# The first projection of a hybrid S5/RG-LRU/mLSTM network: from float32 matmuls to three products of high and low parts

## Chip, core and metric

The kernel runs on one core of one Trainium2 chip. The metric is the device time of one launch in microseconds (us), the median of the runs.

## The reference, cut to what matters

Two layers work on 256 context and 1024 latent positions of width 1024. Layer 0 is the one that is changed: a normalised, modulated input is projected; the first 1024 columns of the projection are `u`, the input of the S5 scan.

```python
h_lat = rms_norm(x, norm_g[l]) * (1.0 + sc[:, None]) + sh[:, None]
h_ctx = rms_norm(ctx, norm_g[l]) * (1.0 + scc) + shc
...
def split_proj(h):
    return jnp.split(h @ w_in, [S5_WIDTH, 2 * S5_WIDTH, 2 * S5_WIDTH + RG_WIDTH], axis=-1)
u_c, gs_c, xr_c, gr_c = split_proj(h_ctx)
...
grp = lambda u: u.astype(jnp.float32).reshape(u.shape[0], u.shape[1], S5_GROUPS, S5_GROUP)
ys_c, ys_l = prefix_bidir(s5_scan, (grp(u_c),), (grp(u_l),), s5p(0), s5p(1))
```

## The kernel before, in words

Everything is held feature-major: a tile has 128 features on the partitions and the 1280 positions along them, and the input h is eight such tiles, called k. Five instruction streams (SyncE, TensorE, ScalarE, VectorE, GpSimd) are written out by hand and meet at semaphores; `past(name, n)` is the value that a wait wants. Each stream runs in its written order, so what stands behind a wait stands still.

Layer 0 begins with transposes of the input and the sum of its squares. `norm(0)` follows: ScalarE takes the root (L1272), VectorE forms a diagonal of the scales (L1804), TensorE spreads it over the partitions with six matmuls, and then, for each k, VectorE scales (L1820) and ScalarE adds the shift and writes `HT`, the full float32 input (L1281).

The projection of u has eight output tiles m. TensorE makes each of 8 k by 3 segments of positions (512, 512, 256) in float32 (L829). The weights of a tile (128x1024) come from memory into one of two places `Wv[:, s]`. ScalarE evicts each tile from PSUM (L1324) and stores it (L1327). Between some tiles TensorE transposes S5 parameters (L817, L833), which VectorE copies out and turns into tables, up to `s5_tables` (L1933).

Ahead of the evictions ScalarE waits for the whole input, issues seven loads of the S5 parameters (L1307), whose place is used by the norm until then, and does short steps on them in turn with VectorE (L1310 to L1318).

Behind the projection comes a loop over sixteen batches of four S5 groups. For each batch VectorE builds maps (L1956 to L1958), TensorE transposes them, GpSimd builds output maps in one of two buffers (L2551 to L2557), ScalarE stores these (L1345) and writes the scan's inputs (L1352). GpSimd may write a buffer again when its last store has landed, two batches later. The stage behind that (the RG-LRU projections) reads `HT` and begins when the loop has ended.

A later part of the kernel, the second layer's norm and input projection, already works with two parts of each value: ScalarE writes a high part in the format fp32r (L1281), VectorE the difference to the full value (`low_part`, L1795), and TensorE adds three products, high by high, high by low and low by high (`PARTS`). There, GpSimd splits the weights (L2637, L2640).

Of the kernel before, what the change touches and what calls it, by code (L numbers as in the profile page):

```python
# [15 lines left out]
F32 = mybir.dt.float32  # L16
# [5 lines left out]
P = 128  # L22
# [62 lines left out]
MID_SIGNALS = {"diag_ready": ("diag0", 1), "scale_row": ("scale0", 1), "sq_total": ("sq_sum", DT - 1), "sq_added": ("mod_row", 5), "ss_mm1": ("mod_cols", 1),  # L85
    "xcv_stored0": ("mod0_in2", 16), "z_stored0": ("mod0_in3", 16), "z_stored1": ("mod0_in4", 16),
    "gs_w0": ("u_w0", 64), "gs_w1": ("u_w1", 64), "glu_g0": ("rows_in", 16 * 15), "glu_g1": ("x_in", 16 * 5), "y_high": ("par_t", 3),
    "y_low": ("csig", 1), "ao_high": ("par_ready", 2), "ao_low": ("s5_nat", 1), "bo_high": ("s5_at", 1), "bo_low": ("s5_bct", 4),
# [11 lines left out]
def build(nc, A, out):  # L100
    with ExitStack() as ctx:
# [44 lines left out]
        HT = at(HTo, DT * TOK).rearrange("p (k t) -> p k t", k=DT)  # L146
# [117 lines left out]
        u_stage = at(YTo, 2 * TOK).rearrange("p (z s j) -> p z s j", z=2, s=T)  # L264
# [21 lines left out]
        sa = at(YTo + 4608, 384).rearrange("p (v r g) -> p v r g", v=3, r=2)  # L286
        tB = at(YTo + 2560, 2048).rearrange("p (r h g) -> p r h g", r=2, h=HC)
# [43 lines left out]
        HTs = [over(f"h_part{q}", DT * TOK, AR0 + 4 * o)[:, :].rearrange("p (k t) -> p k t", k=DT) for q, o in enumerate((HTo, XTo))]  # L331
        WXs = [over(f"in_weight_parts{z}", 2048, o)[:, :].rearrange("p (s k n) -> p s k n", s=2, k=DT) for z, o in enumerate((GW0, AR0 + 4 * 45248))]
# [165 lines left out]
        def _(sp):  # L498
# [21 lines left out]
            for s in range(2):  # L520
                sp.wait_ge(*past(f"u_mm{s}", 4))
# [239 lines left out]
        def _(pe):  # L761
# [41 lines left out]
            for (c0, n), row in zip(MODC, mod_rows):  # L803
                for b in range(0, n, P):
                    g = 2 * ((c0 + b) // P)
                    last = nc.tensor.transpose(ps[:, 7, g:g + 2], row[:, b:b + P], ident[0:2, 0:2])
            last.then_inc(sem("mod_cols"), 1)
            pe.wait_ge(*past("diag0", 1))
            for b, (o, n) in ((0, (ps[:, 6, 0:CTX], 2)), (2, (ps[:, 4], 4)), (6, (ps[:, 5], 4))):
                last = mm(o, ones[:, :], diag0[:, b:b + n].rearrange("p b c -> p (b c)"), 0, 1)  # L810
# [9 lines left out]
            for m in range(DT):  # L820
                i, s = m // 2, m % 2
                pe.wait_ge(*past(f"u_w{s}", 16 * i + 16))
                if i:
                    pe.wait_ge(*past(f"u_ev{s}", i))
                for t0, n in SEGS:
                    for k in range(DT):
                        if t0 == 0 and m == 0:
                            pe.wait_ge(*past("ht_ready", 2 * k + 2))
                        last = mm(ps3[s][:, t0:t0 + n], Wv[:, s, k], HT[:, k, t0:t0 + n], k, DT)  # L829
                last.then_inc(sem(f"u_mm{s}"), 1)  # L830
# [422 lines left out]
        def _(act):  # L1253
# [15 lines left out]
            def norm(l):  # L1269
                act.wait_ge(*past(f"ss_mm{l}", 1))  # L1270
                if l == 0:
                    nc.scalar.activation(rsc0, ps[:, 6, 0:NBLK], ACT.Sqrt, bias=cols[:, 0:1], scale=1.0 / D).then_inc(sem("rms0"), 1)  # L1272
                else:
                    nc.scalar.activation(rsc, ps[:, 3, 0:NBLK], ACT.Sqrt, bias=cols[:, 0:1], scale=1.0 / D).then_inc(sem("rms1"), 1)
                    act.wait_ge(*past("scale_mm", 1))
                    nc.scalar.activation(rrow, ps[:, 6, 0:CTX], ACT.Copy).then_inc(sem("scale_row"), 1)
                for k in range(DT):
                    for w, (t0, n) in ((1, (0, CTX)), (0, (CTX, LAT))):
                        act.wait_ge(*past(f"nt_ready{l}", 2 * k + 2 - w))
                        o, i_ = (HT if l == 0 else HTs[0])[:, k, t0:t0 + n], ntmp[l][k % 2][:, t0:t0 + n]  # L1280
# [11 lines left out]
            modulation_row(4)  # L1292
            norm(0)

            act.wait_ge(*past("ht_ready", 16))
# [24 lines left out]
            with act.Fori(0, 4) as i:  # L1320
                for s in range(2):
                    act.wait_ge(*past(f"u_mm{s}", i + 1))
                    act.wait_ge(*past(f"u_stored{s}", 16 * i))
                    nc.scalar.activation(u_stage[:, s, ::-1, :].rearrange("p s j -> p j s"),  # L1324
                                         ps3[s].rearrange("p (j s) -> p j s", s=T), ACT.Copy).then_inc(sem(f"u_ev{s}"), 1)
                    act.wait_ge(*past(f"u_ev{s}", i + 1))
                    act.dma_start(u_d[bass.ds(2 * i + s, 1)].rearrange("o p t -> p (o t)"),  # L1327
                                  u_stage[:, s].rearrange("p s j -> p (s j)")).then_inc(sem(f"u_stored{s}"), 16)
# [418 lines left out]
        def _(dve):  # L1747
# [29 lines left out]
            def modulation(l):  # L1777
# [8 lines left out]
                link(V.tensor_tensor(MODv[:, l, 0:nt], ps[:, 7, 0:2 * nt].rearrange("p (n w) -> p n w", w=2),  # L1786
# [5 lines left out]
            def low_part(k):  # L1792
                dve.wait_ge(*past("ht1_high", k + 1))
                for w, (t0, n) in ((1, (0, CTX)), (0, (CTX, LAT))):
                    last = V.scalar_tensor_tensor(out=HTs[1][:, k, t0:t0 + n], in0=ntmp[1][k % 2][:, t0:t0 + n], scalar=MODv[:, 1, k, w:w + 1],  # L1795
                                                  in1=HTs[0][:, k, t0:t0 + n].bitcast(F32), op0=ALU.add, op1=ALU.subtract)
                last.then_inc(sem("ht1_low"), 1)

            def norm(l):
                dve.wait_ge(*past(f"rms{l}", 1))  # L1800
                if l == 0:
# [12 lines left out]
                for k in range(DT):  # L1814
                    if k >= 2 and l == 0:
                        dve.wait_ge(*past("ht_ready", 2 * k - 2))
                    elif k >= 2:
                        dve.wait_ge(*past("ht1_low", k - 1))
# [3 lines left out]
                    if l == 1 and k:  # L1822
                        low_part(k - 1)
                if l == 1:
                    low_part(DT - 1)
# [49 lines left out]
            dve.wait_ge(*past("al_ready", 1))  # L1875

# [97 lines left out]
            state_maps(0, 0)  # L1974
            dve.wait_ge(*past("s5_in", 128))
# [548 lines left out]
        def _(pool):  # L2524
# [7 lines left out]

            pool.wait_ge(*past("s5_tables", 1))
# [230 lines left out]
```

## Time and profile before

| | us |
|---|---|
| median of 3 runs | 2887.0 (2885.62 to 2890.07) |
| the profiled execution | 2886.27 |
| its span, first to last instruction | 2884.7 |
| busy in the span: TensorE, VectorE, GpSimd, ScalarE | 2691.8, 1509.4, 980.7, 819.7 |
| mean granted TensorE clock | 0.967 |

Times in the rows are us from the start of the span, unless marked ns. PE is TensorE, DVE VectorE, ACT ScalarE, POOL GpSimd, SP SyncE; a q behind the name is the engine's sequencer. A busy share is an average over stages; which engine sets the pace of one stage has to be read from that stage.

### The profile page before, as it was taken

The numbers are of one execution on the slowest core, as the hardware profiler recorded it, in microseconds if no ns is written. First come the engines' busy times: TensorE is split into PE (matmuls) and PEld (weight loads), VectorE is DVE, ScalarE is ACT, GpSimd is POOL, SyncE is SP. The second block draws the span as 40 slices with busy tenths as digits, with TensorE's granted clock in tenths as the row PEclk, the third lists the DMA queues.
The fourth block names the chain that finished last, engine by engine and source line by source line (L and its number), as shares of the span: only waits on it lengthen the run. The fifth ranks groups of instructions, "written<-read, shape, count | busy, mean of one in ns | idle before, by whom it ended". The sixth has DMA issues, their size and how long they took to land.

```text
span 2884.7 us, 37630 instructions
## 1 busy us (share of the span) xinstructions
PE 2691.8 (93%) x13237; PEld 2064.4 (72%) x13237; DVE 1509.4 (52%) x2338; ACT 819.7 (28%) x989; POOL 980.7 (34%) x1161
## 2 busy tenths in 40 slices
PE   7997889999979999989988999989899999999998
PEld 2457754544447778878876777768888988888787
DVE  3447755888872214432327455685565454655610
ACT  2315625264361103221112111211324132331310
POOL 0009967887500000011232333434443333341000
PEclk9999999999999998999989999999999999999999
DMA  7213320110117566441132222445222131304521
GB/s 293 80 59 110 106 69 24 53 40 22 48 31 239 180 189 209 95 184 34 40 84 75 87 100 102 153 154 210 97 99 75 48 106 56 108 32 147 160 88 44
DMA packets 257689, 297.98 MB, mean 103 GB/s; under 512 B 34929, under 2 KB 217497, under 8 KB 257185
## 3 DMA queue, kind: packets, MB, share of 16 engines
q1 hardware_dynamic: 201568, 206.60, 22.5%
q10 hardware_dynamic: 51168, 73.04, 7.0%
q0 software_dynamic: 4832, 16.78, 2.0%
q8 instruction: 70, 1.15, 0.2%
q14 instruction: 51, 0.41, 0.0%
HBM read 203.09 MB, written 93.29 MB: 103 GB/s over the span
## 4 chain that ended last, share of the span: by engine, by line
PE 68%; DVE 11%; ACT 4%; issue 3%; DMA 1%; POOL 1%; DVEq 0%; ACTq 0%; POOLq 0%; SPq 0%
PE ps L132 59%; PE ps L1220 6%; PE ps L1061 1%; PE ps L1067 1%; DMA arena<-in_mod_w 1%; DVE xc_part L2311 1%; DVE arena L492 1%; DVE arena L2018 1%; DVE s_scan_tmp L2016 1%; DVE s_scan_tmp L2014 1%; DVE arena L2068 0%; ACT arena L1393 0%; ACT L1393 0%; DVE arena L2036 0%; PE ps L1225 0%
## 5 line engine op out<-in xcount | busy, mean ns | idle before, releaser
L132 PE MATMUL ps<-arena,weights 128*128 128x512 f32 (+2 forms) x2432 | 742.8, 478 | 46.2 <-ACT arena L1393 19.6
L132 PEld LDWEIGHTS ps<-arena,weights 128*128 128x128 f32 (+1 forms) x2432 | 394.3, 175 | 385.5 <-issue 323.6
L132 PE MATMUL ps<-h_part,in_weight_parts 128*128 128x512 f32 (+1 forms) x1920 | 414.5, 377 | 14.9 <-DVE arena L2229 9.4
L132 PEld LDWEIGHTS ps<-h_part,in_weight_parts 128*128 128x128 f32 x1920 | 339.9, 191 | 85.6 <-issue 17.2
L132 PE MATMUL ps<-v_part,p_part 128*128 128x512 f32 x1248 | 293.5, 394 | 0.1
L132 PEld LDWEIGHTS ps<-v_part,p_part 128*128 128x128 f32 x1248 | 233.1, 189 | 48.8 <-issue 0.9
L132 PE MATMUL ps<-q_part,xc_part 128*128 128x256 f32 x1920 | 249.9, 290 | 14.7 <-DVE v_part L2311 10.7
L132 PEld LDWEIGHTS ps<-q_part,xc_part 128*128 128x128 f32 x1920 | 239.5, 196 | 16.3 <-DVE v_part L2311 11.5
L1220 PE MATMUL ps<-wo_part,mx_part 128*128 128x512 f32 x768 | 183.8, 400 | 7.1 <-DVE mx_part L2311 6.2
L2637 POOL TENSOR_TENSOR in_weight_parts<-weights,ones 128x1024 fp32r<-128x1024 f32 x32 | 78.9, 2467 | 303.4 <-PE ps L132 186.8
L1220 PEld LDWEIGHTS ps<-wo_part,mx_part 128*128 128x128 f32 x768 | 145.7, 191 | 41.4 <-issue 6.5
L2716 POOL TENSOR_TENSOR decays<-decays,p_full 128x256 f32<-128x256 f32 (+1 forms) x128 | 149.0, 1164 | 64.1 <-DVE p_full L2418 37.9
L132 PE MATMUL ps<-ao_part,out_weight_parts 128*128 128x512 f32 (+1 forms) x576 | 116.4, 363 | 8.2 <-DVE ao_part L2095 8.2
L132 PE MATMUL ps<-bo_part,out_weight_parts 128*128 128x512 f32 (+1 forms) x576 | 116.3, 362 | 4.4 <-DVE bo_part L2095 4.4
L2143 DVE SCALAR_TENSOR_TENSOR arena<-ps,modulation,arena 128x256 f32 (+3 forms) x32 | 32.6, 1060 | 158.3 <-PE ps L132 158.3
L132 PEld LDWEIGHTS ps<-ao_part,out_weight_parts 128*128 128x128 f32 x576 | 96.7, 191 | 25.8 <-issue 8.5
L132 PE MATMUL ps<-y_part,out_weight_parts 128*128 128x512 f32 (+1 forms) x576 | 114.7, 361 | 0.0
L2090 DVE COPY arena<-arena 64x1280 f32 x16 | 26.1, 1630 | 168.9 <-PE ps L132 168.5
L132 PEld LDWEIGHTS ps<-bo_part,out_weight_parts 128*128 128x128 f32 x576 | 96.3, 190 | 22.2 <-DVE bo_part L2095 2.7
L132 PE MATMUL ps<-arena 128*128 128x160 f32 (+2 forms) x608 | 106.8, 319 | 2.9 <-ACT arena L1505 2.9
L132 PEld LDWEIGHTS ps<-y_part,out_weight_parts 128*128 128x128 f32 x576 | 96.6, 191 | 17.8
L2551 POOL TENSOR_TENSOR arena<-arena 128x640 f32 x16 | 32.9, 2055 | 215.7 <-DVE arena L1933 210.7
(379 smaller groups left out, 3998.6 us busy)
## 6 DMA issues: line engine op xcount, KB each, us to landing
weights<-in_e_w_in SPq DMA_DIRECT2D x32, 512.0 KB, 4.1
weights<-in_o_w_in SPq DMA_DIRECT2D x32, 512.0 KB, 4.4
s_out_maps<-arena ACTq DMA_DIRECT2D x16, 640.0 KB, 3.0
weights<-in_mod_w POOLq DMA_DIRECT2D x20, 512.0 KB, 4.8
arena<-s_out_maps SPq DMA_DIRECT2D x16, 640.0 KB, 4.3
ml_xcv<-arena ACTq DMA_DIRECT2D x16, 640.0 KB, 3.0
xc_full<-ml_xcv SPq DMA_DIRECT2D x4, 2560.0 KB, 8.9
xm_tiles<-ml_xm SPq DMA_DIRECT2D x16, 640.0 KB, 3.8
```

What stands on the lines that cost most here:

```text
L132: return nc.tensor.matmul(o, lhsT, rhs, start=(k == 0), stop=(k == n - 1))
L492: link(V.scalar_tensor_tensor(out=o, in0=o, scalar=1.0 / (2 * c + 1), in1=z2, op0=ALU.add, op1=ALU.mult))
L1061: nc.tensor.matmul(psG[:, t0:t0 + n], WFs[:, s, 0], xco[:, s, t0:t0 + n], start=False, stop=False, skip_group_check=True)
L1067: last = nc.tensor.matmul(psG[:, t0 + o:t0 + o + r.shape[1]], WFs[:, s, 1], r, start=False, stop=False, skip_group_check=True)
L1220: nc.tensor.matmul(ps[:, 2 * (b % 4) + h], Mbs[x][b % 2][:, k], Wos[w][k][:, BANK * h:BANK * h + BANK], start=(k == 0 and n == 0), stop=Fa ...
L2014: V.tensor_tensor(s2[:, ::-1], z, A2h, ALU.mult).then_inc(sem("scan_v"), 1)
L2016: V.tensor_tensor(s1, s1, s2, ALU.add).then_inc(sem("scan_v"), 1)
L2018: V.tensor_tensor(w, w, s1, ALU.add).then_inc(sem("scan_v"), 1)
L2143: V.scalar_tensor_tensor(out=o, in0=a, scalar=MOD[:, bass.ds(4 * i + (2 * (16 + s) + w), 1)], in1=x, op0=ALU.mult, op1=ALU.add).then_inc(s ...
L2551: GP.tensor_tensor(go(pg1), pw(PWFsum), cc(CT[:, 0]), ALU.mult)
L2637: GP.tensor_tensor(WXs[s][:, 0], Wv[:, s], ones[:, :].unsqueeze(1).to_broadcast([P, DT, P]), ALU.mult).then_inc(sem("w_high"), 1)
L2716: GP.tensor_tensor(Sp[:, z, s0:s1], Sp[:, z, s0:s1], PR[:, z, o:o + s1 - s0], ALU.add).then_inc(sem("sums"), 1)
```

## The change

Input and weights of the projection of u are split into a high part in fp32r and a low part, and each tile is the sum of the three products in `PARTS`. VectorE makes the low part of the input (`low_part` now serves both layers) and the low weights of tiles 0 and 1; GpSimd the low weights of tiles 2 to 7; ScalarE the high weights, each behind the eviction of the tile two before it. Tiles 0 and 1 are computed together, k by k, as the input arrives. ScalarE's wait ahead of the S5 loads is now for the last low part. `HT`, which later stages read, is formed from the two parts by eight additions, five on VectorE and three on GpSimd, each when tile 7 no longer needs that k; the writers of the scan's inputs wait for them. The scale of the context is copied out of PSUM, and some PSUM banks and places of temporaries change.

```diff
+        HLOW = over("h_low", DT * TOK, AR0 + 4 * YTo)[:, :].rearrange("p (k t) -> p k t", k=DT)
+        HT = over("h_full", DT * TOK, AR0 + 4 * HTo, F32)[:, :].rearrange("p (k t) -> p k t", k=DT)
+        hs = (HTs[0], HLOW)
+        wu = [WUs[m if m < 2 else 2 + m % 2] for m in range(DT)]
...
-            with sp.Fori(1, 4) as i:
-                for s in range(2):
-                    sp.wait_ge(*past(f"u_mm{s}", i))
-                    sp.dma_start(Wv[:, s], ew_in[bass.ds(2 * i + s, 1)].rearrange("m p k n -> p (m k) n")).then_inc(sem(f"u_w{s}"), 16)
+            for m in range(2, DT):
+                sp.wait_ge(*past("u_wh", m - 1))
+                sp.wait_ge(*(past("u_wd", 2) if m < 4 else past("u_wl", m - 3)))
+                sp.dma_start(Wv[:, m % 2], ew_in[m:m + 1].rearrange("m p k n -> p (m k) n")).then_inc(sem(f"u_w{m % 2}"), 16)
...
+            def u_product(m, k):
+                for q, (a, b) in enumerate(PARTS):
+                    for t0, n in SEGS:
+                        last = mm(ps3[m % 2][:, t0:t0 + n], wu[m][:, a, k], hs[b][:, k, t0:t0 + n], 3 * k + q, 3 * DT)
+                return last
+
+            pe.wait_ge(*past("u_wh", 2))
+            pe.wait_ge(*past("u_wd", 2))
+            pe.wait_ge(*past("scale_row0", 1))
+            for k in range(DT):
+                pe.wait_ge(*past("h_low", k + 1))
+                for m in range(2):
+                    last = u_product(m, k)
+                    if k == DT - 1:
+                        last.then_inc(sem(f"u_mm{m}"), 1)
+            for m in range(2, DT):
                 i, s = m // 2, m % 2
...
+                pe.wait_ge(*past("u_wl", m - 1))
+                pe.wait_ge(*past(f"u_ev{s}", i))
+                for k in range(DT):
+                    last = u_product(m, k)
+                    if m == DT - 1:
+                        last.then_inc(sem("u_last"), 1)
...
                     nc.scalar.activation(rsc0, ps[:, 6, 0:NBLK], ACT.Sqrt, bias=cols[:, 0:1], scale=1.0 / D).then_inc(sem("rms0"), 1)
+                    act.wait_ge(*past("scale0", 1))
+                    nc.scalar.activation(rrow0, ps[:, 5, 0:CTX], ACT.Copy).then_inc(sem("scale_row0"), 1)
...
+            def u_weights_high(m):
+                act.wait_ge(*past(f"u_w{m % 2}", 16 * (m // 2) + 16))
+                nc.scalar.activation(wu[m][:, 0], Wv[:, m % 2], ACT.Copy).then_inc(sem("u_wh"), 1)
+
+            u_weights_high(0)
+            u_weights_high(1)
             norm(0)
 
-            act.wait_ge(*past("ht_ready", 16))
+            act.wait_ge(*past("h_low", DT))
...
+            act.wait_ge(*past("xt_spilled", 16))
+            for m in range(DT):
+                i, s = m // 2, m % 2
+                act.wait_ge(*(past(f"u_mm{s}", i + 1) if m < DT - 1 else past("u_last", DT)))
...
+                if m + 2 < DT:
+                    u_weights_high(m + 2)
...
+                act.wait_ge(*past("h_back", 5))
+                act.wait_ge(*past("h_back2", 3))
...
+                    for m in range(2):
+                        dve.wait_ge(*past("u_wh", m + 1))
+                        V.tensor_tensor(wu[m][:, 1], Wv[:, m], wu[m][:, 0].bitcast(F32), ALU.subtract).then_inc(sem("u_wd"), 1)
...
+                    if k:
+                        low_part(l, k - 1)
+                low_part(l, DT - 1)
...
             state_maps(0, 0)
+            for k in (0, 2, 4, 6, 7):
+                dve.wait_ge(*past("u_last", k + 1))
+                V.tensor_tensor(HT[:, k], HTs[0][:, k].bitcast(F32), HLOW[:, k].bitcast(F32), ALU.add).then_inc(sem("h_back"), 1)
...
+            for m in range(2, DT):
+                pool.wait_ge(*past("u_wh", m + 1))
+                GP.tensor_tensor(wu[m][:, 1], Wv[:, m % 2], wu[m][:, 0].bitcast(F32), ALU.subtract).then_inc(sem("u_wl"), 1)
+            for k in (1, 3, 5):
+                pool.wait_ge(*past("u_last", k + 1))
+                GP.tensor_tensor(HT[:, k], HTs[0][:, k].bitcast(F32), HLOW[:, k].bitcast(F32), ALU.add).then_inc(sem("h_back2"), 1)
```

## Rows read from the trace of the kernel before

**Rows 1.** Timeline of TensorE, u tiles: start, us, engine, line, operation, count.

```profile
148.07 17.35 PE L132 MATMUL ps<-arena,weights 128*128 128x512 f32 x48
165.26 1.06 PE L817 MATMUL ps<-ident,arena 128*128 128x128 f32 x8
...
202.28 17.35 PE L132 MATMUL ps<-arena,weights 128*128 128x512 f32 x48
```

**Rows 2.** Busy time of each engine in the loop's window (PE, PEld, DVE, ACT, POOL).

```profile
212.65:375.64 162.99, 134.28 (x1253) 122.46 (x1251) 126.03 (x109) 96.20 (x135) 156.77 (x80) 0.98 0.30 102
```

**Rows 3.** Timeline of GpSimd: first, second and fourth batch begin; brackets: idle before.

```profile
212.65 1.92 POOL L2551 TENSOR_TENSOR arena<-arena 128x640 f32 x1 [210.69 <-DVE arena L1933]
...
222.71 2.47 POOL L2551 TENSOR_TENSOR arena<-arena 128x640 f32 x1 [0.27 <-POOL arena L2557]
...
244.97 2.12 POOL L2551 TENSOR_TENSOR arena<-arena 128x640 f32 x1 [0.27 <-POOL arena L2557]
```

**Rows 4.** Timeline of all engines around the first norm's start.

```profile
60.75 1.28 ACT L1272 ACT_TABLE_LOAD   x1
...
63.26 0.27 ACT L1272 ACTIVATE arena<-ps,const_cols 128x10 f32<-128x10 f32 x1 [1.23 <-PE ps L132]
...
63.81 1.49 DVE L1804 TENSOR_TENSOR arena<-ident,arena 128x1280 f32<-128x1280 f32 x1
...
65.36 4.63 PE L132 MATMUL ps<-arena,ones 128*128 128x256 f32 x6 [0.48 <-DVE arena L1804]
...
70.12 12.76 DVE L1820 SCALAR_TENSOR_TENSOR arena<-arena,norm_scale,ps 128x256 f32<-128x256 f32 x16 [4.50 <-PE ps L132]
```

**Rows 5.** Splitting weights elsewhere: ns min/median/max, first and last start.

```profile
L1458 ACT ACTIVATE out_weight_parts<-weights x24: 1040/1058/1064, 1113.7 to 1460.5; 128x1024 fp32r<-128x1024 f32 x24
...
L2640 POOL TENSOR_TENSOR in_weight_parts<-weights,in_weight_parts x32: 2347/2842/3527, 1501.0 to 1999.1; 128x1024 fp32r<-128x1024 f32 x32
```

**Rows 6.** Timeline of VectorE, ScalarE and TensorE, the second layer's norm.

```profile
1503.99 3.04 DVE L1810 TENSOR_TENSOR arena<-ident,arena 128x1280 f32<-128x1280 f32 x1
...
1511.90 0.48 DVE L1820 SCALAR_TENSOR_TENSOR norm_tmp<-arena,norm_scale 128x256 f32<-128x256 f32 x1 [4.87 <-ACT arena L1276]
...
1534.91 3.27 DVE L1795 SCALAR_TENSOR_TENSOR h_part<-norm_tmp,modulation,h_part 128x256 fp32r<-128x256 f32 x4
...
1511.42 0.38 ACT L1276 ACTIVATE arena<-ps 128x256 f32<-128x256 f32 x1 [7.81 <-PE ps L132]
...
1516.91 30.06 PE L132 MATMUL ps<-h_part,in_weight_parts 128*128 128x512 f32 x144 [5.53 <-DVE h_part L1795]
...
1550.70 14.34 PE L132 MATMUL ps<-h_part,in_weight_parts 128*128 128x512 f32 x72
```

**Rows 7.** Busy time by engine, then granted clock (0.50), after an idle stretch.

```profile
389.00:391.00 2.00, 1.71 (x2) 0.84 (x3) 1.57 (x7) 0.00 (x0) 1.45 (x6) 0.50 1.13 311
```

**Rows 8.** Timeline of ScalarE: first S5 load, eviction of tile 0, its store.

```profile
84.08 0.36 ACTq L1307 DMA_DIRECT2D arena<-in_s_a_re  x1
...
102.55 2.40 ACT L1324 ACTIVATE arena<-ps 128x1280 f32<-128x1280 f32 x1
...
105.15 0.38 ACTq L1327 DMA_DIRECT2D u_chunks<-arena  x1
```

**Rows 9.** Timeline of VectorE: last copies, first maps, skip diagonals, second maps' end.

```profile
202.48 3.60 DVE L1885 COPY arena<-ps 64x256 f32<-64x256 f32 x8 [14.40 <-PE ps L817]
...
211.97 1.10 DVE L1956 TENSOR_TENSOR arena<-arena 128x512 f32<-128x512 f32 x1
...
222.41 1.21 DVE L1924 TENSOR_TENSOR weights<-ident,weights 16x1024 f32<-16x1024 f32 x1 [4.58 <-DMA weights<-in_s_d]
...
228.37 2.48 DVE L1958 TENSOR_TENSOR arena<-arena 128x512 f32 x1
```

**Rows 10.** TensorE's timeline past the second batch's transposes; the page's DMA issues.

```profile
234.75 1.96 PE L132 MATMUL ps<-arena,weights 64*16 64x128 f32 x32
...
s_out_maps<-arena ACTq DMA_DIRECT2D x16, 640.0 KB, 3.0
```

More of the change, by code:

```diff
@@ L145, in build @@
         HTo, XTo, WZo, YTo, RB = 0, 10240, 10240, 20480, 30848
-        HT = at(HTo, DT * TOK).rearrange("p (k t) -> p k t", k=DT)
         XT = at(XTo, DT * TOK).rearrange("p (k t) -> p k t", k=DT)
@@ L331, in build @@
         HTs = [over(f"h_part{q}", DT * TOK, AR0 + 4 * o)[:, :].rearrange("p (k t) -> p k t", k=DT) for q, o in enumerate((HTo, XTo))]
+        HLOW = over("h_low", DT * TOK, AR0 + 4 * YTo)[:, :].rearrange("p (k t) -> p k t", k=DT)
+        HT = over("h_full", DT * TOK, AR0 + 4 * HTo, F32)[:, :].rearrange("p (k t) -> p k t", k=DT)
+        hs = (HTs[0], HLOW)
+        rrow0 = at(RB + 15248, CTX)
+        WUs = [over(f"u_weight_parts{z}", 2048, o)[:, :].rearrange("p (q k n) -> p q k n", q=2, k=DT)
+               for z, o in enumerate((AR0 + 4 * (RB + 6144), AR0 + 4 * (RB + 4096), GW0, AR0 + 4 * (XTo + 5120)))]
+        wu = [WUs[m if m < 2 else 2 + m % 2] for m in range(DT)]
         WXs = [over(f"in_weight_parts{z}", 2048, o)[:, :].rearrange("p (s k n) -> p s k n", s=2, k=DT) for z, o in enumerate((GW0, AR0 + 4 * 45248))]
@@ L805, in _ @@
                     g = 2 * ((c0 + b) // P)
-                    last = nc.tensor.transpose(ps[:, 7, g:g + 2], row[:, b:b + P], ident[0:2, 0:2])
+                    last = nc.tensor.transpose(ps[:, 4, g:g + 2], row[:, b:b + P], ident[0:2, 0:2])
             last.then_inc(sem("mod_cols"), 1)
             pe.wait_ge(*past("diag0", 1))
-            for b, (o, n) in ((0, (ps[:, 6, 0:CTX], 2)), (2, (ps[:, 4], 4)), (6, (ps[:, 5], 4))):
+            for b, (o, n) in ((0, (ps[:, 5, 0:CTX], 2)), (2, (ps[:, 6], 4)), (6, (ps[:, 7], 4))):
                 last = mm(o, ones[:, :], diag0[:, b:b + n].rearrange("p b c -> p (b c)"), 0, 1)
@@ L818, in natural_maps @@
                 last.then_inc(sem("s5_bct"), 1)
-            for m in range(DT):
-                i, s = m // 2, m % 2
[L822 to L830, printed above, removed]
+            def u_product(m, k):
[13 more added lines that the diff above has]
+            for m in range(2, DT):
+                i, s = m // 2, m % 2
+                pe.wait_ge(*past("u_wl", m - 1))
[4 more added lines that the diff above has]
+                        last.then_inc(sem("u_last"), 1)
+                if m < DT - 1:
+                    last.then_inc(sem(f"u_mm{s}"), 1)
                 if m == 2:
@@ L1318, in _ @@
             nc.scalar.activation(lt[:, 1], lt[:, 0], ACT.Exp, scale=-1.0).then_inc(sem("lam_exp"), 1)
-            with act.Fori(0, 4) as i:
-                for s in range(2):
-                    act.wait_ge(*past(f"u_mm{s}", i + 1))
-                    act.wait_ge(*past(f"u_stored{s}", 16 * i))
[L1324 to L1328, printed above, removed]
+            act.wait_ge(*past("xt_spilled", 16))
+            for m in range(DT):
+                i, s = m // 2, m % 2
+                act.wait_ge(*(past(f"u_mm{s}", i + 1) if m < DT - 1 else past("u_last", DT)))
+                if i:
+                    act.wait_ge(*past(f"u_stored{s}", 16 * i))
+                nc.scalar.activation(u_stage[:, s, ::-1, :].rearrange("p s j -> p j s"),
+                                     ps3[s].rearrange("p (j s) -> p j s", s=T), ACT.Copy).then_inc(sem(f"u_ev{s}"), 1)
+                act.wait_ge(*past(f"u_ev{s}", i + 1))
+                act.dma_start(u_d[m:m + 1].rearrange("o p t -> p (o t)"),
+                              u_stage[:, s].rearrange("p s j -> p (s j)")).then_inc(sem(f"u_stored{s}"), 16)
+                if m + 2 < DT:
+                    u_weights_high(m + 2)
             act.wait_ge(*past("s5_tables", 1))
@@ L1814, in norm @@
                 for k in range(DT):
[L1815 to L1818, printed above, removed]
+                    if k >= 2:
+                        dve.wait_ge(*past(("h_low", "ht1_low")[l], k - 1))
                     for w, (t0, n) in ((1, (0, CTX)), (0, (CTX, LAT))):
@@ L1875, in _ @@
             dve.wait_ge(*past("al_ready", 1))
+            dve.wait_ge(*past("xt_spilled", 16))
             def natural_maps(w):
```

34 lines of the change are left out of this document (16 added, 18 removed), and 2 rows, old and new, of the table MID_SIGNALS.

## The prediction

> **What bounds the kernel now.** I read the page's shares first: TensorE is busy in 93% of a span of 2884.7 us, so the obvious guess is that fewer TensorE cycles in the projection of u mean less time. Shares say nothing about one stage, so I then read the timeline of that stage. A tile of u is 24 float32 matmuls, recorded as 48, and takes 17.35 us; with the 0.9 us of transposes between two tiles the tiles start every 18.1 us, and the last one ends at 219.6 [rows 1]. What comes next is the loop over sixteen batches of four groups. The timeline of GpSimd shows that its work there starts at 212.65, seven us before TensorE has finished u, released by VectorE's tables, and then runs batch after batch; in the window from 212.65 to 375.64 GpSimd is busy for 156.8 of 163.0 us, VectorE for 126 and TensorE for 134 [rows 2, 3]. So the loop is GpSimd's. The stage behind it waits for the loop. A gain on TensorE counts only if GpSimd can begin its batches earlier, and if nothing stops it inside them.
>
> **The change, part by part, from the start of the stage.**
>
> *Ahead of the norm.* ScalarE now copies the high parts of two weight tiles before it loads the root's table. The table load starts at 60.75 and the root at 63.26 [rows 4]. A 128x1024 copy into the reduced format takes 1.05 us [rows 5], two of them back to back move the load to some 62.7 and the root, no longer waiting, to 64.0: +0.7. The matmuls that spread the scale end 4.63 us after their start, at 70.0, and VectorE starts at 70.12; now a copy of the context's scale lies between. In the second layer's norm, where it already exists, VectorE starts 0.5 us after that copy has begun [rows 6], so the norm starts at 71.2 (70.0 + 0.7 + 0.5) in place of 70.1. The two low parts of weights on VectorE are hidden in its wait for those matmuls (4.5 us by the bracket of the row at 70.12 [rows 4]).
>
> *The norm with two parts, two tiles together.* The second layer's norm is the same code on the same shapes, so I price by it whole. VectorE starts at 1511.90 and ends its last low part at 1538.2, 26.3 us later; TensorE starts 5.0 us after VectorE and needs 30.06 us for two tiles of 72 matmuls [rows 6]. Laid on 71.2: TensorE starts at 76.2 and has both tiles at 106.3; the last low part is there at 97.5. One such tile with nothing in the way takes 14.3 us [rows 6], so 1.5 of the 30.06 are not matmul time at full clock; I take them as the price of TensorE starting after an idle stretch, and use it again below. (The profile grants 0.50 of the clock, 1.2 GHz, for the first us after an idle stretch elsewhere too [rows 7].)
>
> A tile thus costs 14.3 in place of 17.35: 3 us less for each of the six tiles that follow, 18 in all. The Trainium skill (TensorE: Matmul & The Clock Gate, LDWEIGHTS) puts a load of 128 columns at 107 ns, by which it would hide behind even a 256-column matmul; an estimate of a tile by that page is 12.8 us and the sum below would be some 9 us smaller. The second layer's tile is the measured duration of the same thing, so 14.3 stands.
>
> *Where that gain goes first: ScalarE.* ScalarE waits for the last low part before it issues the seven loads of the S5 inputs (their place is still used by the norm), then does its chain on them, and only then evicts tile 0. Before, the first issue was at 84.08 and the eviction at 102.55, 18.5 us later [rows 8]. Before, nobody cared: TensorE went on with the second tile, and had its weights. Now the third tile needs a weight copy that is queued on ScalarE behind the eviction, and a subtraction on GpSimd behind that. 97.5 + 18.5 = 116.0 for the eviction; 2.6 until its store is issued and 0.4 for the issue [rows 8]; 1.05 for the high part; 2.35 for the low part on an undisturbed GpSimd (the minimum of 32 [rows 5]); hand-offs 0.2: tile 2 starts at 122.6. TensorE, done at 106.3, stands for 16.3 us, and loses 1.5 to the clock again. Later tiles find their weights ready (eviction to low part is 6.5 us, a tile 14.3). So tile 2 ends at 138.4, then 0.2, four tiles with 0.9 each: tile 7 runs from 199.4 to 213.7. It was 202.3 to 219.6: of 18 us and more, 2.9 are left at its start and 5.9 at its end.
>
> *The sums that restore the full input.* Later stages read it in full, so eight 128x1280 additions follow as tile 7 frees each k: three on GpSimd ahead of its batches, five on VectorE between the first batch's maps and the second's. The first of GpSimd's can start at 203.0. Its nearest row is the subtraction of 128x1024: 2.35 at the least, 2.84 in the median, 3.53 at most [rows 5], so 2.9 to 4.4 for 1280 columns. By the Trainium skill (GPSIMD Engine Reference, Elementwise, side-by-side cycle accounting) some 2.6 cycles an element give an estimate of 2.8 us; with it the last sum would end at 212.9.
>
> VectorE is busy at that time with two-input operations, and two rows show what that does: the same 128x1280 product of identity and scale takes 1.49 us with GpSimd idle and 3.04 with GpSimd at work in the second layer [rows 4, 6]; the first map operation of the loop, begun before GpSimd, takes 1.10, later ones 2.48 [rows 9]. So VectorE pays double and GpSimd up to half more. The Trainium skill (GPSIMD Engine Reference, Specifications) has the two engines share their way into SBUF and names contention where VectorE reads two SBUF inputs, which speaks against putting these sums side by side; by that rule the trace agrees. I take 4.0 for GpSimd's sums: 215.0. From 203.2 (its last copy, 3.8 after tile 7's start [rows 1, 9]) VectorE's tables need 5.9 alone (206.08 to 211.97 [rows 9]) and 11.8 beside GpSimd: 215.0 too. GpSimd's batches start at 215.1 in place of 212.65, and the first takes 11.1 as the later ones do, not 10.06 [rows 3], since VectorE no longer rests beside it. By GpSimd alone its fourth batch begins at 215.1 + 33.4 = 248.5, before 244.97: +3.5.
>
> *VectorE's branch is worse.* 215.0 + 7.2 for the first maps (three at 2.4, now that none begins before GpSimd) + five sums at 3.0 = 237.2; then skip diagonals and second maps, 8.4 (222.41 to 230.85 [rows 9]): 245.6. From the maps to the end of TensorE's transposes was 3.9 (230.85 to 234.75 [rows 10]); TensorE has stood for over ten us, so + 1.5: 251.0. Then ScalarE stores GpSimd's second map, landing 3.0 later [rows 10]: 254.3 with the issue. GpSimd's fourth batch writes the same buffer and waits for that store. Before, the fourth began at 244.97, so the loop, and all behind it, is 9.3 us late. After this VectorE, which has 126 us of work to GpSimd's 157 in the sixteen batches [rows 2], catches up.
>
> The profiled execution took 2886.3 (2884.7 span and 1.6 around it), 0.7 below the median of 2887.0. 2886.3 + 9.3 = 2895.6, or 2896.3 against the median. At nothing I cost the evictions' new place (same size, same engine) and the state inputs' new wait for all eight sums: it ends at 237.2, on ScalarE, whose next work that anyone waits for is the store at 251; five us of copies (some 5 a batch) fit between. If VectorE's sums ended after 246, that cover would be gone and each us would be one more.
>
> **Rivals.**
> *GpSimd only.* From the second maps to the landed store are 8.7 us (245.6 to 254.3), so maps ready before 239.8 no longer hold GpSimd at 248.5; that is so if VectorE's five sums average under 1.8 us. Then only GpSimd's late start counts: +3.5, 2890.5. For it: VectorE runs alone at half the price. Against: both rows with GpSimd busy show the double.
> *No contention at all.* GpSimd's last sum starts at 210.1, when its k is free, and ends at 213.1: +0.4, 2887.4, though tile 7 ends six us sooner. By the rule on weight loads (the Trainium skill, TensorE: Matmul & The Clock Gate) the time would come out here as well, 9.3 - 9 = +0.3; two measured tiles of 14.3 us leave it a few hundredths, which are in this rival's chance.
> *Faster.* TensorE's stand before tile 2 does not come about, because the eviction of tile 0 isn't held up by the S5 chain. Then 16.3 + 1.5 = 17.8 us come off everything behind: 9.3 - 17.8 = -8.5, 2878.5. It decides if tile 2 starts before about 109. Against it: order of ScalarE's code, and rows 8.
> *Slower still.* TensorE does the late transposes at half clock throughout (+2.4) and the sums cost 3.7: +15, 2902.
>
> **How the numbers follow.** Forecast 0.50, GpSimd only 0.20, no contention 0.08, faster 0.11, slower still 0.11. 0.2% (5.8 us) is about what a measurement of this kernel tells from no change. The forecast (6 to 12 late) and the worst case are slower: 0.60; GpSimd only and no contention, with the low edge of the forecast: 0.29; faster 0.11. The range takes in all but the fast case and the far half of the worst: 2885 to 2903; the forecast's own is 2893 to 2899.
>
> **What would show it.** TensorE idle from 106 to 122 before tile 2, with ScalarE's eviction at 116; 14.3 us a tile; tile 7 ending near 213.7; GpSimd's batches starting near 215; VectorE's five sums near 3.0 each; GpSimd waiting once ahead of its fourth batch. Wrong if GpSimd starts before 212, if tile 2 starts near 110, or if the stage behind the loop does not move with it.

## The result, and the profile after

The kernel with the change takes 2898.4 us (median of 7 runs, 2895.73 to 2902.51) beside 2887.4 us for the kernel before (7 runs, 2880.82 to 2890.08). The ratio is 1.0042, its 95% interval 1.0032 to 1.0052: slower, by 11 us of medians. Forecast were 2896.3 us and slower by 9.3.

The profiled execution took 2900.53 us, its span is 2898.8, and TensorE is busy for 2680.9 us of it, 10.9 less than before. So TensorE's work did shrink, and the time grew. Where the span grew is read in the same places as before, from the front of the stage to its end.

The timeline of ScalarE and VectorE after the change, around the start of the first norm, answers to [rows 4]: start, us, engine, line, operation, count, and in brackets the idle time before.

```profile
60.86 1.99 ACT L1319 ACTIVATE u_weight_parts<-weights 128x1024 fp32r<-128x1024 f32 x2
62.87 1.28 ACT L1293 ACT_TABLE_LOAD   x1
64.16 0.27 ACT L1293 ACTIVATE arena<-ps,const_cols 128x10 f32<-128x10 f32 x1
...
66.55 2.36 DVE L1844 TENSOR_TENSOR u_weight_parts<-weights,u_weight_parts 128x1024 fp32r<-128x1024 f32 x2
71.44 0.48 DVE L1858 SCALAR_TENSOR_TENSOR arena<-arena,norm_scale 128x256 f32<-128x256 f32 x1 [2.52 <-ACT arena L1295]
```

The root is at 64.16 (forecast 64.0), the norm at 71.44 (71.2). VectorE still waits 2.52 us after its two low weights, so they were hidden.

TensorE, ScalarE and GpSimd in the same timeline, where tiles 0 and 1 end and tile 2 begins; [rows 8] are the rows of before.

```profile
76.44 1.41 PE L133 MATMUL ps<-h_part,u_weight_parts 128*128 128x512 f32 x3 [5.54 <-DVE h_low L1831]
...
106.31 0.74 PE L133 MATMUL ps<-h_part,u_weight_parts 128*128 128x512 f32 x3
123.40 1.44 PE L133 MATMUL ps<-h_part,u_weight_parts 128*128 128x512 f32 x3 [16.34 <-POOL u_weight_parts L2576]
...
97.74 0.36 ACTq L1337 DMA_DIRECT2D arena<-in_s_a_re  x1
...
109.77 0.20 ACT L1340 ACTIVATE arena<-arena 128x1 f32<-128x1 f32 x1 [3.51 <-DMA arena<-in_s_c_im]
...
116.97 0.22 ACT L1348 ACTIVATE s_scan_tmp<-s_scan_tmp 128x16 f32<-128x16 f32 x1 [3.35 <-DVE s_scan_tmp L1900]
117.10 2.31 ACT L1356 ACTIVATE arena<-ps 128x1280 f32<-128x1280 f32 x1
...
119.84 1.06 ACT L1319 ACTIVATE u_weight_parts<-weights 128x1024 fp32r<-128x1024 f32 x1 [0.44 <-ACT arena L1356]
...
120.98 2.36 POOL L2576 TENSOR_TENSOR u_weight_parts<-weights,u_weight_parts 128x1024 fp32r<-128x1024 f32 x1 [119.02 <-ACT u_weight_parts L1319]
```

Read the bracket at 123.40, then go back: TensorE stood for 16.34 us and was released by GpSimd's low weights (120.98 to 123.34), these by ScalarE's high weights at 119.84, these by the eviction at 117.10, and that by nothing but its place in ScalarE's order, behind the short steps on the S5 inputs.

Busy time of each engine in four stretches, then the granted clock, the DMA share and GB/s: the first 4.6 us of tile 2, all of tile 2, tile 3, and tile 6, which starts at 185.21.

```profile
123.40:128.00 4.60, 4.60 (x13) 3.83 (x14) 0.00 (x0) 1.06 (x1) 2.38 (x1) 0.50 0.88 238
123.40:140.20 16.80, 16.80 (x73) 14.15 (x74) 0.00 (x0) 1.06 (x1) 2.38 (x1) 0.83 0.37 101
140.30:154.45 14.15, 14.15 (x75) 12.04 (x74) 13.12 (x46) 3.58 (x2) 2.42 (x1) 1.00 0.25 85
185.21:199.30 14.09, 14.09 (x75) 11.86 (x73) 3.37 (x8) 2.97 (x2) 2.41 (x1) 1.00 0.12 48
```

The timeline of TensorE, the last row of tile 6:

```profile
198.78 0.75 PE L133 MATMUL ps<-h_part,u_weight_parts 128*128 128x512 f32 x3
```

From the start of its first row to the end of its last, 185.21 to 199.53, a tile is 14.3 us at the full clock, where the same count gave 17.35 before [rows 1]. The stretches above end a little sooner, where the next transposes begin, and so show 14.1. The tile behind the stand is 2.7 us longer than those: the granted clock is 0.50, the slower level, from 123.40 to 128.00, and 0.83 over the whole tile. Tile 7 ends at 214.5; before it was 219.6.

GpSimd's timeline at the end of the projection, beside [rows 3]: three sums, then the starts of the first four batches.

```profile
203.99 2.96 POOL L2579 TENSOR_TENSOR h_full<-h_part,h_low 128x1280 f32<-128x1280 f32 x1 [12.91 <-PE ps L133]
207.51 3.35 POOL L2579 TENSOR_TENSOR h_full<-h_part,h_low 128x1280 f32<-128x1280 f32 x1 [0.56 <-PE ps L133]
211.03 3.72 POOL L2579 TENSOR_TENSOR h_full<-h_part,h_low 128x1280 f32<-128x1280 f32 x1 [0.18 <-PE ps L133]
218.81 1.96 POOL L2599 TENSOR_TENSOR arena<-arena 128x640 f32 x1 [4.06 <-DVE arena L1971]
...
231.22 2.62 POOL L2599 TENSOR_TENSOR arena<-arena 128x640 f32 x1 [0.27 <-POOL arena L2605]
...
244.60 2.00 POOL L2599 TENSOR_TENSOR arena<-arena 128x640 f32 x1 [0.33 <-issue]
...
257.12 1.68 POOL L2599 TENSOR_TENSOR arena<-arena 128x640 f32 x1 [2.08 <-DMA s_out_maps<-arena]
```

VectorE in the same stretch, beside [rows 9]: its tables, maps, sums, skip diagonals and second maps.

```profile
204.07 3.96 DVE L1964 TENSOR_TENSOR arena<-arena 128x1024 f32<-128x1024 f32 x1
207.96 3.98 DVE L1965 TENSOR_TENSOR arena<-arena 128x1024 f32<-128x1024 f32 x1
211.86 3.57 DVE L1966 TENSOR_TENSOR arena<-arena 128x640 f32<-128x640 f32 x1
215.35 0.68 DVE L1967 TENSOR_TENSOR arena<-arena 128x512 f32<-128x512 f32 x1
216.06 1.22 DVE L1968 TENSOR_TENSOR arena<-arena 128x1024 f32<-128x1024 f32 x1
...
221.56 2.42 DVE L1996 TENSOR_TENSOR weights<-arena 128x512 f32<-128x512 f32 x1
223.90 14.16 DVE L2015 TENSOR_TENSOR h_full<-h_part,h_low 128x1280 f32<-128x1280 f32 x5
237.99 2.67 DVE L1962 TENSOR_TENSOR weights<-ident,weights 16x1024 f32<-16x1024 f32 x1
...
245.05 2.40 DVE L1996 TENSOR_TENSOR arena<-arena 128x512 f32 x1
```

GpSimd's first batch, at 218.81, waits 4.06 us for VectorE's tables, not for GpSimd's own sums, which ended at 214.75. VectorE's first three table operations end 0.7 to 1.1 us after the GpSimd sum that each lies beside; the one at 216.06, of the form of the first two and with no GpSimd operation beside it, takes 1.22. GpSimd's fourth batch, 12.15 us later than before, is released by the store of its second map, as forecast. GpSimd's last batch ends at 389.30 (375.64 before), and the scan behind the loop starts at 401.27 (386.44 before): 14.8 us late, and the spans differ by 14.1. The two rows are those of GpSimd's first fill of the scan, after and before:

```profile
401.27 0.15 POOL L2610 MEMSET arena<- 128x64 f32 x1 [11.97 <-issue]
...
386.44 0.15 POOL L2562 MEMSET arena<- 128x64 f32 x1 [10.81 <-issue]
```

This profiled execution is 2.1 us above the median of its kernel and the one of before 1.1 below, so of the medians 11 us are left.

### The profile page after: what moved, and what is told of

Read it like the earlier page. It is cut to its first block, busy times and chain, and to the rows that moved or that the text cites. A ratio compares the mean times of both kernels' runs of the same rounds, so it can differ in the third digit from the quotient of the medians.

```text
span 2898.8 us, 38009 instructions
## 1 busy us (share of the span) xinstructions
PE 2680.9 (92%) x13429; PEld 2100.6 (72%) x13429; DVE 1554.0 (54%) x2361; ACT 829.3 (29%) x998; POOL 1015.2 (35%) x1170
## 4 chain that ended last, share of the span: by engine, by line
PE 70%; DVE 9%; ACT 4%; issue 2%; DMA 1%; POOL 1%; DVEq 0%; ACTq 0%; SPq 0%; POOLq 0%
PE ps L133 61%; PE ps L1241 5%; PE ps L1082 1%; PE ps L1088 1%; DVE arena L499 1%; ACT arena L1429 1%; ACT L1429 0%; PE ps L1246 0%; DVE arena L2257 0%; DVE xc_part L2352 0%; PE ps L1195 0%; POOL decays L2741 0%; DVE arena L2109 0%; DVE s_scan_tmp L2057 0%; DVE s_scan_tmp L2055 0%
## 5 line engine op out<-in xcount | busy, mean ns | idle before, releaser
L133 PE MATMUL ps<-h_full,weights 128*128 128x512 f32 (+1 forms) x1152 | 425.0, 531 | 22.1 <-DMA weights<-in_e_w_in 8.0
L133 PEld LDWEIGHTS ps<-h_full,weights 128*128 128x128 f32 x1152 | 221.5, 193 | 218.7 <-issue 197.8
L133 PE MATMUL ps<-v_part,p_part 128*128 128x512 f32 x1248 | 299.6, 400 | 0.1
L133 PE MATMUL ps<-arena,weights 64*16 64x128 f32 (+2 forms) x896 | 182.2, 404 | 16.9 <-ACT arena L1429 14.4
L133 PEld LDWEIGHTS ps<-arena,weights 64*16 64x16 f32 (+1 forms) x896 | 103.5, 148 | 92.2 <-issue 64.1
## 6 DMA issues: line engine op xcount, KB each, us to landing
xc_full<-ml_xcv SPq DMA_DIRECT2D x4, 2560.0 KB, 10.1
```

What stands on the lines that cost most here:

```text
L133: return nc.tensor.matmul(o, lhsT, rhs, start=(k == 0), stop=(k == n - 1))
```

## The experiments

All times are medians. The profile gives a second reading: the start of GpSimd's fourth batch, and that of the scan behind the loop.

| kernel | us | less before | ratio to before, 95% | fourth batch | scan |
|---|---|---|---|---|---|
| before | 2887.4 | | | 244.97 | 386.44 |
| with the change | 2898.4 | +11.0 | 1.0042 [1.0032, 1.0052] | 257.12 | 401.27 |
| e1, two evictions ahead of the S5 chain | 2886.7 | 0.0 | 1.0003 [0.9993, 1.0013] | 245.38 | 389.33 |
| e2, no sums | 2884.7 | -2.0 | 0.9999 [0.9990, 1.0009] | 242.58 | 384.37 |
| e3, no sums on VectorE | 2891.9 | +5.2 | 1.0021 [1.0010, 1.0033] | 251.81 | 394.78 |
| e4, no sums on GpSimd | 2889.7 | +3.0 | 1.0016 [1.0006, 1.0026] | 249.43 | 390.64 |
| e5, e1 and e2 together | 2870.0 | -14.4 | 0.9951 [0.9938, 0.9964] | 230.56 | 372.20 |
| e6, e1 and early tables | 2874.6 | -9.8 | 0.9967 [0.9954, 0.9980] | 231.18 | 375.20 |
| b1, before with early tables | 2884.3 | -0.1 | 0.9997 [0.9987, 1.0007] | 244.37 | 385.51 |
| e7, e6 without sums | 2867.0 | -17.2 | 0.9946 [0.9932, 0.9959] | 227.21 | 368.55 |

"Less before" is the difference of the medians of runs taken side by side: the kernel before had 2886.7 us beside e1 to e4, 2884.4 beside e5, e6 and b1, and 2884.2 beside e7. The changed kernel was not run again beside the experiments; what an experiment gives or takes is told below as the difference between two such figures, and an interval of the ratios is worth 3 to 4 us either way. e2 to e5 and e7 write zeros that later stages read. That does not touch their time: from the scan to the last instruction the ten profiled executions take 2495.3 to 2500.3 us, those with zeros 2495.3 to 2498.4.

**e1: the evictions ahead of the S5 chain.** ScalarE evicts tiles 0 and 1 and copies the high weights of tiles 2 and 3 before it waits for the S5 inputs. Nothing else differs from the changed kernel.

```diff
+            def u_evicted(m):
...
+            act.wait_ge(*past("xt_spilled", 16))
+            u_evicted(0)
+            u_evicted(1)
+
             act.wait_ge(*past("s5_in", 16 * 7))
...
-            for m in range(DT):
+            for m in range(2, DT):
+                u_evicted(m)
```

> ScalarE evicts tiles 0 and 1 and copies the high weights of tiles 2 and 3 between the issue of the seven S5 loads and its wait for them; nothing is left out. Theory (TensorE's 16.3 us stand before tile 2 comes from the eviction queued behind the S5 chain): eviction of tile 0 at about 105.5 in place of 117.1, tile 2 starts at about 112 in place of 123.4, everything behind 11.5 us earlier, about 2887 and no change against the kernel before. Rival (the S5 chain, now 3.5 us later, holds up the tables, or the loop does not move with TensorE): tile 2 early, but the time stays within 3 us of the changed kernel's 2898.

The timeline of e1 where tile 2 begins, and GpSimd's first batch:

```profile
106.84 2.44 ACT L1344 ACTIVATE arena<-ps 128x1280 f32<-128x1280 f32 x1 [9.56 <-PE ps L133]
...
113.27 1.33 PE L133 MATMUL ps<-h_part,u_weight_parts 128*128 128x512 f32 x3 [4.77 <-POOL u_weight_parts L2582]
...
207.62 1.94 POOL L2605 TENSOR_TENSOR arena<-arena 128x640 f32 x1 [4.06 <-DVE arena L1977]
```

The stand is down to 4.77 us, tile 2 starts 10.1 us sooner, GpSimd's first batch 11.2 and its fourth 11.7, and the time is 11.0 less. The kernel is level with before. The 11.6 us that went from the stand were on the path, all but in full. 4.77 of it stay, and tile 2 still loses to the clock: 15.7 us to the start of its transposes, where the undisturbed tile has 14.2 and the changed kernel 16.8.

**e2, e3 and e4: the sums.** In e2 all eight sums are replaced by fills with zeros, in e3 VectorE's five, in e4 GpSimd's three. The waits, the places and the counts of instructions stay. A fill of 128x1280 takes 1.12 us on VectorE and 1.17 on GpSimd, so they take the size of a sum away and not its place.

```diff
-                V.tensor_tensor(HT[:, k], HTs[0][:, k].bitcast(F32), HLOW[:, k].bitcast(F32), ALU.add).then_inc(sem("h_back"), 1)
+                V.memset(HT[:, k], 0.0).then_inc(sem("h_back"), 1)
...
-                GP.tensor_tensor(HT[:, k], HTs[0][:, k].bitcast(F32), HLOW[:, k].bitcast(F32), ALU.add).then_inc(sem("h_back2"), 1)
+                GP.memset(HT[:, k], 0.0).then_inc(sem("h_back2"), 1)
```

> All eight sums that restore the full input are replaced by memsets of the same tiles, so the later stages read zeros. Theory (sums and tables of VectorE and GpSimd slow each other): VectorE's tables take 5.9 us again in place of 14, GpSimd's batches start at about 212 in place of 218.8, the fourth at about 244.5 in place of 257.1, time about 2886 (12.5 less). Rival (the loss is TensorE's stand, the sums are hidden): within 2 us of 2898.

> Only VectorE's five sums are memsets (zeros there), GpSimd's three are real. Theory: tables still end near 218 and GpSimd's batches start at 218.8; without VectorE's sums beside them the first batches take about 11 us, nothing waits for the second map's store, fourth batch at about 252: 5 us less than the changed kernel, about 2893.5. Rival (VectorE's branch is all of the loss, as the prediction's sum had it from 215 on): 9 us less, about 2889.

> Only GpSimd's three sums are memsets (zeros there), VectorE's five are real. Theory: tables end near 210, GpSimd's batches start at about 212, VectorE's second maps end near 241 in place of 247.4, fourth batch still waits for the store, at about 250.5: 6.5 us less, about 2892. Rival (GpSimd's sums are cheap because they lie in its idle time): no more than 2 us less.

The timeline in e4, where GpSimd has no sums: two of the same table operations, VectorE's sums, GpSimd's last fill and its first batch. The last row is from e3: GpSimd's fourth batch.

```profile
203.48 1.23 DVE L1964 TENSOR_TENSOR arena<-arena 128x1024 f32<-128x1024 f32 x1
...
205.76 0.82 DVE L1966 TENSOR_TENSOR arena<-arena 128x640 f32<-128x640 f32 x1
...
212.48 14.19 DVE L2015 TENSOR_TENSOR h_full<-h_part,h_low 128x1280 f32<-128x1280 f32 x5
...
210.42 1.17 POOL L2579 MEMSET h_full<- 128x1280 f32 x1 [2.35 <-PE ps L133]
211.56 2.52 POOL L2599 TENSOR_TENSOR arena<-arena 128x640 f32 x1
...
251.81 2.11 POOL L2599 TENSOR_TENSOR arena<-arena 128x640 f32 x1 [0.27 <-POOL arena L2605]
```

e2 comes out 13.0 us below the changed kernel, e3 5.8 and e4 8.0. All three times are 1.3 to 2.3 us below their forecasts, 0.7 of which is the lower time of before beside them. e4 shows the part that I had under-priced: without GpSimd's sums the table operations fall from 3.96 and 3.57 us to 1.23 and 0.82, and GpSimd's first batch starts at 211.56 in place of 218.81. (The tables are ready at 209.30; GpSimd comes 2.3 us later, behind its own last fill.) e3 speaks against the rival by which only GpSimd's late start counts: VectorE's five sums are worth 5.8 us by themselves, with the first batch where it was (218.74). They count in two ways. The fourth batch starts 5.3 us sooner; 2.1 of these are the wait for the store, the other 3.2 GpSimd's own pace: its first two batches, no longer beside VectorE's sums, take 10.1 and 11.6 us in place of 12.4 and 13.4, of which the third gives 1.0 back.

**e5: both together.** e1 with the fills of e2.

> Both of the earlier edits at once: evictions of tiles 0 and 1 ahead of the S5 wait, and all eight sums as memsets (later stages read zeros). Theory (two separate losses, ScalarE's queue worth 11.5 us and the sums 13.5): they add, about 2873, 0.5% faster than the kernel before; this is what the cheaper products are worth when nothing is lost behind them. Rival (one loss hides the other): no better than 2884.

Against before it stands 25.4 us lower than the changed kernel; the two parts gave 11.0 and 13.0 alone, 24.0 in sum. So the two losses add, and between them they turned a time 0.5% below before (with fills in the sums' places) into one 0.4% above it.

**e6: tables early, sums late.** A version with complete output. It has e1's order on ScalarE; of TensorE's four groups of transposes of S5 parameters the last three come sooner, by a quarter of a tile to one and a quarter, two of them in the midst of tiles 4 and 5; VectorE builds the maps of both first batches before its sums; GpSimd does its first two batches before its three sums.

```diff
+                    if m in (4, 5) and k == 5:
+                        natural_maps(m - 4, 1)
...
-                elif 3 <= m < 7:
-                    natural_maps((m - 3) // 2, (m - 3) % 2)
+                elif m in (3, 4):
+                    natural_maps(m - 3, 0)
...
+            dve.wait_ge(*past("u_mm0", 4))
             state_maps(0, 0)
+            state_maps(0, 1)
             for k in (0, 2, 4, 6, 7):
...
+            output_maps(0)
+            for k in (1, 3, 5):
+                pool.wait_ge(*past("u_last", k + 1))
+                GP.tensor_tensor(HT[:, k], HTs[0][:, k].bitcast(F32), HLOW[:, k].bitcast(F32), ALU.add).then_inc(sem("h_back2"), 1)
+            with pool.Fori(1, NB // 2) as i:
+                output_maps(i)
```

> Nothing is left out. Evictions of tiles 0 and 1 ahead of the S5 wait; the four groups of eight transposes of S5 parameters come at the end of tile 3, inside tile 4, at its end and inside tile 5, in place of the ends of tiles 3 to 6, so VectorE's tables end near 180; GpSimd makes its first two batches before its three sums, VectorE its first two batches of maps (after tile 6) before its five sums and the skip diagonals. Theory (GpSimd's start and VectorE's branch are what the loop waits for): GpSimd's first batch at about 180, its third waits for TensorE's loop and starts near 212, the fourth near 224 in place of 245 in the kernel before: about 2866. Rival (the loop is paced by another engine from the start, so early batches only wait): no earlier than 2880.

It takes 2874.6 us, ratio 0.9967: faster than both kernels, but 8.6 us above the forecast, and 11 to 12 above it if one allows for the lower time of before beside it. The timeline of e6, GpSimd, VectorE, and TensorE:

```profile
183.91 1.71 POOL L2604 TENSOR_TENSOR arena<-arena 128x640 f32<-128x640 f32 x1 [0.98 <-DVE arena L1979]
...
204.80 12.34 POOL L2615 TENSOR_TENSOR h_full<-h_part,h_low 128x1280 f32<-128x1280 f32 x3
217.11 2.91 POOL L2604 TENSOR_TENSOR arena<-arena 128x640 f32 x1
...
231.18 1.67 POOL L2604 TENSOR_TENSOR arena<-arena 128x640 f32 x1 [1.84 <-PE ps L133]
...
203.41 17.96 DVE L2025 TENSOR_TENSOR h_full<-h_part,h_low 128x1280 f32<-128x1280 f32 x5
...
226.02 1.19 PE L133 MATMUL ps<-ident,arena 128*128 128x128 f32 x4 [6.53 <-DVE weights L2017]
```

GpSimd starts at 183.91, and none of its sums lies beside VectorE's tables any more. But now the sums of both engines lie side by side: 4.1 us each on GpSimd, 3.6 on VectorE. VectorE's lag matrices come behind its sums, TensorE waits 6.53 us for them, and GpSimd's fourth batch for TensorE. That was my reading of the miss; e7 tests it.

**b1: the kernel before with early tables**, the same moves in float32, to see whether e6's gain has anything to do with the change.

> The kernel before, in float32, with the same early transposes and VectorE's first two batches of maps before the skip diagonals; nothing is left out. Theory: GpSimd's first batch at about 191 in place of 212.65, but its third waits for TensorE, whose loop can't start before 222.5, so the fourth starts near 241 in place of 245: about 4 us less, 2883. That bounds what the early tables give without the cheaper products. Rival (all of the gain of the kernel above is the order, none the products): about 20 us less, 2867.

The timeline of b1: GpSimd's first three batches, and ScalarE's store of the first map.

```profile
193.47 1.91 POOL L2553 TENSOR_TENSOR arena<-arena 128x640 f32 x1 [191.52 <-DVE arena L1935]
...
204.88 2.12 POOL L2553 TENSOR_TENSOR arena<-arena 128x640 f32 x1 [0.27 <-POOL arena L2559]
...
229.39 0.34 ACTq L1347 DMA_DIRECT2D s_out_maps<-arena  x1
...
233.04 2.46 POOL L2553 TENSOR_TENSOR arena<-arena 128x640 f32 x1 [19.68 <-DMA s_out_maps<-arena]
```

GpSimd starts 19.2 us sooner and then stands for 19.68: with two buffers, its third batch waits for the store of the first map, and ScalarE issues that at 229.39, behind the eviction and store of tile 7 (221.14, 223.63). The time is that of before. By these rows an earlier start of GpSimd is worth nothing in this kernel unless tile 7 ends sooner too; that second half was not run by itself.

**e7: e6 without sums.** Fills in place of the eight sums.

> As the run with early tables (tables and first two sets of maps ahead of the sums, two evictions ahead of the S5 chain, 2874.6 us), but the eight sums write zeros. It asks why that run came out 8 us above its forecast. Theory A: the sums alone. VectorE's five, 3.6 us each beside GpSimd's three, hold VectorE until 221.3, so the lag matrices, the second pair of TensorE's transposes (226.0) and GpSimd's fourth batch (231.2) are late. Five fills at 1.34 us would end at 210. TensorE's first two blocks end at 219.5, so VectorE's copies could start at 219.6 in place of 224.3 and the fourth batch at 226.5: 2870. Theory B: GpSimd's sums (12.3 us for three, in place of some 3.5) count in full, TensorE's chain does not: third batch at 208.3, fourth at 219.5, time near 2863. Theory C: neither matters and the wait ahead of the fourth batch is a store or the state inputs: 231, 2874.

GpSimd in e7, its fills and the two batches behind them:

```profile
204.59 3.37 POOL L2615 MEMSET h_full<- 128x1280 f32 x3
217.00 2.09 POOL L2604 TENSOR_TENSOR arena<-arena 128x640 f32 x1 [9.04 <-DMA s_out_maps<-arena]
...
227.21 2.12 POOL L2604 TENSOR_TENSOR arena<-arena 128x640 f32 x1 [0.27 <-POOL arena L2610]
```

2867.0 us, 7.4 below e6 by the two differences to before (6.1 by the ratios). The fourth batch starts at 227.21; theory A had 226.5 and 2870, B 219.5 and 2863, and the time lies between them, with the fourth batch at A's place. So the sums do cost e6 6 to 7 us. What neither theory had is the row at 217.00: even without sums the third batch waits for the store of the first map, until almost the same moment (217.11 in e6). On GpSimd's own side its three sums are thus free in e6, since they lie in that wait, and what e6 loses is on VectorE's and TensorE's side. GpSimd's sums may have a part in it there: beside them and the third batch VectorE's five take 17.96 us, in the changed kernel 14.16. No run separates that part. The forecast of e6, a third batch at 212, overlooked the same store that stops b1.

## Why the prediction was right, step by step

- *What bounds the stage.* Right. TensorE ends the projection 5 us sooner and is busy for 10.9 us less, and the kernel is slower; in all eight experiments the difference of the time to before is that of the scan's start to within 3.2 us (3.8 in the changed kernel). b1 adds what the prediction had only for the fourth batch: the buffers tie GpSimd to stores that stand behind tile 7, so the loop can't run far ahead of the projection.
- *Ahead of the norm, and two tiles together.* Right: 71.44 for 71.2, TensorE's start 76.44 for 76.2, both tiles done at 107.05 for 106.3.
- *The stand before tile 2.* Right, and shown by e1. Eviction at 117.10 for 116.0, tile 2 at 123.40 for 122.6. The loss to the clock was 2.7 us, not 1.5; a tile is 14.3 as forecast, but the next starts 15.0 us after it (170.25 to 185.21), not 15.2, since the transposes begin before its last row ends. Tile 7 ended at 214.5 for 213.7. The rule on weight loads in the Trainium skill (TensorE: Matmul & The Clock Gate, LDWEIGHTS), from which the prediction had an estimate of 12.8 us a tile, did not hold: 14.3 at a granted clock of 1.00, and the weight loads of this stage are recorded with 188 ns in the median, not 107.
- *GpSimd's sums.* The end is 214.75 for 215.0, and that is luck: two errors cancel. The sums took 2.96, 3.35 and 3.72 us, not 4.0 each, but each waited for its k, the third until 211.03.
- *VectorE's tables beside them.* The term that was mis-sized. I doubled 5.9 us to 11.8 and made both engines ready at 215.0. They took 14.1 (204.07 to 218.15), 2.3 us more; another 0.9 came from their start, and GpSimd started at 218.81 for 215.1. The factor came from another operation beside other work of GpSimd (1.49 to 3.04 [rows 4, 6]); here it is 3.2 (3.96 to 1.23) and 4.4 (3.57 to 0.82), and by the rows it is no factor, but the rest of GpSimd's sum added in front (last section). e4 shows that GpSimd's sums are the cause.
- *VectorE's branch.* The fourth batch waits for the store, as forecast, at 257.12 for 254.3. Of the 2.8 us between, the tables' late end is 3.2; the rest nearly cancels: first maps 5.8 for 7.2, five sums 14.1 for 15.0 (2.83 each for 3.0), skip diagonals and second maps 9.4 for 8.4, transposes and products 6.0 for 5.4, store 3.7 for 3.3. e3 shows that VectorE's sums count, 5.8 us, which excludes the rival in which only GpSimd's start does. What was put at nothing held: ScalarE wrote the state inputs behind the last sum, from 238.25 for 5.0 us, and then stood until 253.57.
- *GpSimd's pace.* Under-priced, and hidden by the branch: its first two batches took 12.4 and 13.4 us, not 11.1, beside VectorE's sums. By GpSimd alone the fourth would have started at about 255.0, only 2.1 before the store let it, where the prediction had 248.5 and 5.8. With VectorE's sums gone (e3) it went at 251.81, by GpSimd alone.
- *Behind the fourth batch.* 12.15 us late there, 14.8 at the scan. In the runs with both engines' sums (the changed kernel, e1, e6) the way from the fourth batch to the scan takes 144 us, in the others 141.1 to 143.0. Between before and the changed kernel that is 2.7 us: 1.5 lie in the batches (132.2 for 130.7 to the end of the last) and 1.2 between it and the scan (12.0 for 10.8). The prediction had nothing for it. I can't say why; no run was made for it.
- *The rivals.* No contention: excluded by e2 to e4. Faster, the eviction not held up: that is e1's place on ScalarE, and it was priced at 17.8 us less; e1 measured 11.0, since a stand of 4.8 us (eviction, high and low weights) and part of the loss to the clock stay. Slower still: little of it came. TensorE's late transposes and products took 6.0 us, where the forecast has 5.4 and this rival 7.8; the sums took 2.83, not 3.7.

The forecast of 9.3 us met 11.0. The mechanism was right, and the tables are the term that was too small. That the two figures lie so close is partly luck: in the two profiled executions the fourth batch is 12.15 us late and the scan 14.8, and the medians differ by less because one execution lay above its kernel's median and the other below.

## What to carry to other kernels

When a stage gets faster on one engine, first find which engine the next stage waits for, and then what new queues the faster form puts in front: here a weight split queued behind an unrelated chain on ScalarE cost 11 us and restoring the full input 13, and that made a change slower that, in a run without the two, is worth 0.5%. Work that is added beside a pacing engine isn't priced by its own duration alone: where both engines read two inputs in SBUF, here an operation of one had to be added to the neighbour's, not a factor put on it. And before an engine is given an earlier start, follow its buffers to the store that frees them.

## What the runs showed of the hardware

Where VectorE's table operations met GpSimd's sums, the rows fit two engines that take turns, and not two that both run at a lower pace. In the rows of the changed kernel GpSimd's sums end at 206.95, 210.86 and 214.75 us; VectorE's table operations, begun beside them, end at 208.03, 211.94 and 215.43, that is 1.08, 1.08 and 0.68 us later, and alone they take 1.23, 1.22 and 0.82. So nearly all of each was done after GpSimd's sum. GpSimd for its part met the end of VectorE's operations: its second sum began 0.52 us before one of these ended and took 3.35 us, the third 0.91 before and took 3.72, the first met none and took 2.96; 2.96 and those overlaps make 3.48 and 3.87. A row's duration here contains the wait for the other engine.

The same sum fits, roughly, where the two engines work side by side for long. GpSimd's 128x640 operations took 2.9 us beside VectorE's sums (233.80 and 236.68 in the changed kernel), VectorE's sums 2.83; GpSimd's take 1.66 alone, VectorE's product of a sum's size 1.49 [rows 4], 3.15 together. In e6 sum stands beside sum: 2.96 and 1.49 would make 4.45, and GpSimd's took 4.1 each. So full turns make each some 0.3 us too long; no run shows where that goes.

The Trainium skill (SBUF — State Buffer, Who interferes with whom) states it as a rule: a VectorE instruction with two inputs in SBUF and a GpSimd instruction that reads SBUF take a shared pair of ports whole and in turn, and one that only writes it does not disturb VectorE. These rows agree with the first part, and e4 with the second: beside a fill of 1.17 us the first table operation took 1.23. No run here measured such a pair by itself.
